# Step-size projection with a 48-column stationary operand, and two output blocks in the opening of the next product

## The chip, the cores and the metric

The kernel runs on one core of a Trainium2 chip. The metric is device time in microseconds (us) of one execution. The instruction streams of the engines (TensorE, VectorE, ScalarE, GpSimd, SyncE; in the profile PE, DVE, ACT, POOL, SP) run side by side, each in its own written order, and meet at semaphores.

## The reference, cut to what matters

One layer of a hybrid decoder over 1024 prompt tokens and 8 x 4 sample tokens, 1056 token columns in all. One input projection gives the inputs of three groups, one of which is a Mamba-2 scan (SSD) with 16 heads; each head has a step size per token:

```
proj = xf @ w_in.astype(f32)
rg_x, rg_gate, ssd_xbc, ssd_z, ssd_dt, xa_q, xa_gate = jnp.split(proj, offs, axis=-1)
dt = jax.nn.softplus(ssd_dt + ssd_dt_bias.astype(f32))
acum = jnp.cumsum(da, axis=2)
mix = jnp.concatenate([rg_out, ssd_out, xa_out], axis=-1) @ w_out.astype(f32)
```

`ssd_dt` is a product of 1056 tokens x 1024 channels with 1024 x 16 weights. `dt` and `acum` are needed by the scan alone, much later.

## The kernel before, in words

**Precision.** A float32 operand is split into a rounded part ("hi", type float32r, by an ACT copy) and the remainder ("lo", by a subtraction). A product w*x is taken as three matmuls, wh*xh, wh*xl and wl*xh (`split_product`, lines 606 to 608). `xh` and `xl` hold the split input for the whole kernel's projections. Each unit of 128 x 1024 weights is loaded by SyncE, rounded by ACT (`hi_units`, line 1062) and its remainder taken by GpSimd (line 530).

**Columns.** The 1056 tokens go in three thirds of 352 columns (c = 0, 1, 2), the 1024 contraction channels in 8 tiles (k = 0 to 7). One block of 128 outputs is therefore 3 x 8 x 3 = 72 matmuls, with a PSUM bank for each third: banks 0 to 2 or 3 to 5.

**Stages.** TensorE works through: R, the recurrent group (8 pairs of projections, gates at line 762), then the step-size projection `project(J_DT, ...)` at line 767, whose 16 outputs go to banks 0 to 2; then O0, the output product of the recurrent group (`out_project(0, U_ORG, 1, ...)`, line 786); then C (projections and convolutions for the scan), K (the scan), O1, X and the normalisation. At the end of a stage TensorE drains and signals (`leave_phase`), while ACT and DVE drain, signal and wait until all three have signalled (`end_phase`); GpSimd and SyncE wait for the three (`enter_after`).

**The opening of O0.** `out_project` has a parameter `wide`. Its first `wide` output blocks (ob) are computed together with k as the outer loop, so that the products of tile k, for all three thirds and all `wide` blocks, come after one wait for `mix_lo` of that tile. At k = 0 each third of each block also waits for its bank (`first_free`). For stage O0 that is `after_recurrence`: block 0 goes to banks 3 to 5 and waits for the last gate (`gate_used`), block 1 goes to banks 0 to 2 and waits for `proj_evac`, that is until the step-size projection has been copied out of these banks. The callback `after_step(n)` comes after each third n = 3*ob + c: for the opening blocks only when all of them are done. It holds two small pieces of TensorE work: at n = 10 (`D_BCAST`) a product that waits for `d_diag`, at n = 13 (`D_TURN`) nine transposes of `d_ts` that wait for `d_decay`.

**ACT in O0.** After the end of R: four DMA issues of `load_part` (line 1107), the rounding of the last four tiles of the recurrent output (`mix_hi_part`, line 1097), then `ssd_prelude(-1)`, which copies the step-size sums with their bias out of banks 0 to 2 into `d_ts` (line 1175) and signals `proj_evac` for each third, then one weight unit. Only then comes `out_steps`, which for each third q stores what DVE added, loads the next part, and at every third q rounds a weight unit; between them stand steps of the softplus and of the decay rows (`ssd_prelude(q)`).

**DVE in O0.** The last four remainders (`mix_lo_part`, line 1449), then `out_steps`: for each third q it waits for `out_ready`, adds the partial sum (line 1459) and does its own step of `ssd_prelude(q)`: at q = 0 the start of the softplus on `d_ts` (line 1396), at q = 1 a step that waits for ACT's Exp, at q = 3 one that waits for ACT's Ln, at q = 6 the nine cumulative sums (line 1535), at q = 7 the rows for `d_diag` (line 1554).

The step-size weights `d_w` (128 x 128 values: 8 tiles of 16 columns) are split into `d_wh` (ACT, line 1132) and `d_wl` (DVE, line 1472) near the start of the kernel, ahead of the preparation of the recurrence's parameters.

Of the kernel before, what the change touches and what calls it, by code (L numbers as in the profile page):

```python
# [23 lines left out]
F32 = mybir.dt.float32  # L24
F32R = mybir.dt.float32r
# [4 lines left out]
P = 128  # L30
# [95 lines left out]
def hybrid_step(nc, A, O):  # L126
    with ExitStack() as top:
# [3 lines left out]
        def sb(stack, name, shape, dt=F32):  # L131
            return stack.enter_context(nc.sbuf_tensor(name, shape, dt))
# [44 lines left out]

        with ExitStack() as c:
            d_w = sb(c, "d_w", [P, NT * NH])
            d_wh = sb(c, "d_wh", [P, NT * NH], F32R)  # L180
            d_wl = sb(c, "d_wl", [P, NT * NH], F32R)
            r_par = sb(c, "r_par", [P, NT, 8])
            r_der = sb(c, "r_der", [P, 3, NT])
            r_tmp = sb(c, "r_tmp", [P, 4, NT])
            r_state = sb(c, "r_state", [P, NT, NB * K1])
            r_h0 = sb(c, "r_h0", [P, NT, NB])
            r_w = sb(c, "r_w", [P, 2, 2 * P])
            r_xpad = sb(c, "r_xpad", [P, PADW + 1])
            r_u = sb(c, "r_u", [P, PADW + 1])
            r_th = sb(c, "r_th", [P, PADW + 1])  # L190
            r_v = sb(c, "r_v", [P, PADW + 1])
            r_a = sb(c, "r_a", [P, PADW + 1])
            r_t = sb(c, "r_t", [P, PADW + 1])
            r_g = sb(c, "r_g", [P, T])
# [407 lines left out]
        def _(pe):  # L602
# [7 lines left out]
            def project(j, wh, wl, m, bank_free, beside=lambda i: None):  # L610


                def product(c, k):
                    cols = slice(CW * c, CW * c + CW)
                    return split_product(bank[0:m, 3 * (j % 2) + c, 0:CW], wh[:, k * m:(k + 1) * m],
                                         wl[:, k * m:(k + 1) * m], xh[:, k, cols], xl[:, k, cols],
                                         k == 0, k == NT - 1)

                if j == J_RG:
                    for k in range(NT):  # L620
                        pe.wait_ge(x_lo, k + 1)
                        for c in range(3):
                            last = product(c, k)
                            if k == NT - 1:
                                last.then_inc(proj_ready, 1)
                    return
                for c in range(3):
                    bank_free(c)
                    for k in range(NT):
                        last = product(c, k)  # L630
                        if k < NT - 1:
                            beside(c * NT + k)
                    last.then_inc(proj_ready, 1)
                    beside(c * NT + NT - 1)
# [129 lines left out]

            pe.wait_ge(d_lo, 1)
            pe.wait_ge(proj_evac, 3 * NT)
            project(J_DT, d_wh, d_wl, NH, lambda c: None)
            leave_phase(pe)

            def ssd_prelude(n):  # L770
# [12 lines left out]

            def after_recurrence(ob, c):
                pe.wait_ge(*((proj_evac, 3 * NT + c + 1) if ob else (gate_used, 3 * (NT - 1) + c + 1)))
            out_project(0, U_ORG, 1, after_recurrence, ssd_prelude)
            leave_phase(pe)


# [261 lines left out]
        def _(act):  # L1051
# [77 lines left out]
                    hi_units(1)  # L1129
            hi_units(3)  # L1130
            act.wait_ge(dw_in, 96)
            fn(d_wh[:], d_w[:], ACT.Copy).then_inc(d_hi, 1)
            softplus_exp(0, r_tmp[:, 1, :])
            softplus_log(0, r_tmp[:, 2, :], r_tmp[:, 3, :])
            act.wait_ge(ident_in, 16)
# [32 lines left out]
            def ssd_prelude(q):  # L1168

                if q == -1:  # L1170
                    act.wait_ge(d_zero, 1)
                    act.wait_ge(dw_in, 96)
                    for c in range(3):
                        act.wait_ge(proj_ready, 3 * J_DT + c + 1)
                        fn(d_ts[0:NH, CW * c:CW * c + CW], bank[0:NH, 3 * (J_DT % 2) + c, 0:CW], ACT.Identity,
                           bias=d_hp[:, 0:1]).then_inc(proj_evac, 1)
                if q == 0:
                    act.wait_ge(d_in, 64)
                    own.did(fn(s_maskr[:], d_c1[:], ACT.Copy))
                    own.did(fn(s_smaskr[:], d_c2[:], ACT.Copy))  # L1180
                    own.did(fn(s_sel[:], d_c3[:].unsqueeze(2).to_broadcast([P, NH, HD]), ACT.Copy))
                    own.did(fn(s_nsel[:], d_c3[:], ACT.Copy, scale=-1.0))
                    own.did(fn(d_hp[:, 2:3], d_hp[:, 1:2], ACT.Exp))
                if q == 1:
                    softplus_exp(1, d_da[:])
                if q == 2:
                    softplus_log(1, d_acum[:], d_lw[:])
                if q == 7:
                    act.wait_ge(d_acum_ready, NC + 1)
                    act.wait_ge(const_set, 3)  # L1190
                    fn(s_acs[0:NH, :], d_acum[:], ACT.Copy).then_inc(d_hi, 1)
                    act.wait_ge(d_last, 1)
                    fn(d_el[:], d_al[:], ACT.Exp).then_inc(d_exp, 1)
                if q == 8:
                    act.wait_ge(d_rows, 1)
                    fn(d_ts[32:48, :], d_da[:], ACT.Exp).then_inc(d_decay, 1)
# [191 lines left out]
        def _(dve):  # L1388
# [80 lines left out]


            dve.wait_ge(d_hi, 1)
            tt_(d_wl[:], d_w[:], d_wh[:].bitcast(F32), ALU.subtract).then_inc(d_lo, 1)
            dve.wait_ge(rpar_in, 48)
            own.did(ts_(r_tmp[:, 0, :], r_par[:, :, 7], -1.0, None, ALU.mult))
            own.did(ts_(r_der[:, 1, :], r_par[:, :, 5], 0.5, None, ALU.mult))
# [40 lines left out]
            def ssd_prelude(q):  # L1516

                r = "p (c i) -> p c i"
                if q == 0:
                    dve.wait_ge(proj_evac, 3 * NT + 3)  # L1520
                    softplus_begin(d_ts[0:NH, :], d_da[:])
                elif q == 1:
                    softplus_add(1, d_da[:], d_acum[:])
                elif q == 3:
                    softplus_end(1, d_ts[0:NH, :], d_da[:], d_acum[:], d_lw[:], d_ts[0:NH, :])
                elif q == 4:
                    own.did(nc.vector.memset(d_ones, 1.0))
                    own.did(ts_(d_da[:], d_ts[0:NH, :], d_hp[:, 2:3], -1.0, ALU.mult, ALU.mult))
                    own.settle()
                elif q == 6:  # L1530
                    dve.wait_ge(d_in, 64)
                    for k in range(NTT):
                        m = min(P, T - k * P)
                        keep = d_keep[:, 0:Q] if k < NC else d_keep[:, Q:Q + ST]
                        nc.vector.tensor_tensor_scan(d_acum[:, k * P:k * P + m], keep, d_da[:, k * P:k * P + m], 0.0,
                                                     ALU.mult, ALU.add).then_inc(d_acum_ready, 1)
                    dve.wait_ge(d_acum_ready, NTT)
                    own.did(copy(d_al[:, 0:NC], d_acum[:, 0:SEQ].rearrange(r, i=Q)[:, :, Q - 1]))
                    own.settle()
                    copy(d_al[:, NC:16], sample(d_acum)[:, :, DS - 1]).then_inc(d_last, 1)  # L1540
                elif q == 7:
                    dve.wait_ge(d_last, 1)
                    for cols, al, i in ((slice(0, SEQ), d_al[:, 0:NC], Q), (slice(SEQ, T), d_al[:, NC:16], DS)):
                        last = tt_(d_da[:, cols].rearrange(r, i=i), al.unsqueeze(2).to_broadcast([NH, 8, i]),
                                   d_acum[:, cols].rearrange(r, i=i), ALU.subtract)
                        if i == Q:
                            own.did(last)
                    last.then_inc(d_rows, 1)
                    dve.wait_ge(d_hi, 2)
                    dve.wait_ge(const_set, 3)  # L1550
                    own.did(tt_(s_acs[32:48, :], d_acum[:], s_acs[0:NH, :].bitcast(F32), ALU.subtract))
                    dve.wait_ge(d_exp, 1)
                    dve.wait_ge(ident_in, 16)
                    tt_(d_dg, ident[0:NH, 0:NH].unsqueeze(1).to_broadcast([NH, 16, NH]),
                        d_el[:].unsqueeze(2).to_broadcast([NH, 16, NH]), ALU.mult).then_inc(d_diag, 1)
                elif q == D_BCAST + 2:
                    dve.wait_ge(d_bcast, 1)
                    copy(s_dec[:].rearrange("p a b -> p (a b)"), bank[:, 7, 0:16 * NH]).then_inc(d_free, 1)
                elif q == D_TURN + 1:
                    dve.wait_ge(d_turned, 1)  # L1560
                    own.did(copy(s_tok[:, 0:NC, :].rearrange("p a b -> p (a b)"), bank[:, 7, 0:NC * 48]))
                    own.did(copy(s_tok[0:ST, NC, :], bank[0:ST, 7, NC * 48:NTT * 48]))
# [384 lines left out]
```

## Time and profile before

| | |
|---|---|
| median of 3 runs | 1233.1 us (1231.5 to 1234.2) |
| the profiled execution, its own time | 1233.64 us |
| span in the profile | 1231.8 us |
| TensorE busy | 1194.5 us, 97% of the span |
| VectorE, ScalarE, GpSimd busy | 50%, 33%, 26% |
| mean granted TensorE clock | 0.987 of full speed |

Matmuls are pipelined: the duration shown for one is longer than the distance from its start to the start of the next, and the distance is what a matmul costs in a dense stream. Times in the timelines are us from the start of the span.

### The profile page before, as it was taken

What the parts mean: (1) busy time and instruction counts of PE and PEld (TensorE: products, weight loads), DVE (VectorE), ACT (ScalarE), POOL (GpSimd) and SP (SyncE); (2) the same over time, 40 slices, a digit from 0 to 9 for tenths busy, and PEclk for the clock granted to TensorE, in tenths of its full rate; (3) what the DMA queues carried; (4) which work ended last, traced back from release to release, by engine and by line L of the source; (5) the groups of instructions that cost most, each with busy time, mean ns of one, the idle gap of its engine ahead of it and who ended that gap; (6) DMA issues with size and microseconds to landing.
All of it is one profiled execution on the core that took longest, in us unless ns stands there. A gap on an engine that the chain in (4) does not pass through costs nothing.

```text
span 1231.8 us, 18044 instructions
## 1 busy us (share of the span) xinstructions
PE 1194.5 (97%) x7689; PEld 1120.6 (91%) x7689; DVE 614.3 (50%) x852; ACT 411.1 (33%) x629; POOL 326.0 (26%) x189
## 2 busy tenths in 40 slices
PE   7999999999999997999999999999999999999996
PEld 7889999799999997888799999999998889999995
DVE  6666666562157777799731448111002443454256
ACT  6556655541122323122143444111123332232124
POOL 1111211122122212354345562221220002123432
PEclk9999999999999997899999999999999999999998
DMA  7111110154411101121132323634200232334112
GB/s 267 56 39 44 45 51 18 35 167 130 130 52 52 35 18 40 53 87 69 65 142 103 126 78 129 191 112 161 69 18 35 103 132 91 148 143 163 47 54 88
DMA packets 43200, 110.46 MB, mean 90 GB/s; under 512 B 5344, under 2 KB 25712, under 8 KB 40688
## 3 DMA queue, kind: packets, MB, share of 16 engines
q1 hardware_dynamic: 26032, 87.67, 19.9%
q10 hardware_dynamic: 17088, 21.64, 5.9%
q8 instruction: 61, 1.00, 0.3%
q14 instruction: 19, 0.16, 0.0%
HBM read 89.19 MB, written 20.11 MB: 89 GB/s over the span
## 4 chain that ended last, share of the span: by engine, by line
PE 90%; DVE 4%; ACT 2%; SPq 1%; issue 1%; POOL 1%; ACTq 0%; DMA 0%; DVEq 0%
PE bank L606 24%; PE bank L608 23%; PE bank L607 23%; PE bank L970 2%; PE bank L981 2%; PE bank L762 2%; PE bank L867 1%; PE bank L874 1%; PE bank L861 1%; PE bank L832 1%; PE bank L815 1%; DVE c_y L1416 1%; PE bank L834 1%; PE bank L958 1%; ACT r_th L1153 1%
## 5 line engine op out<-in xcount | busy, mean ns | idle before, releaser
L606 PE MATMUL bank<-xh,whi 128*128 128x352 f32 x1248 | 406.9, 326 | 9.9 <-DVE wlo L1443 8.3
L530 POOL TENSOR_TENSOR wlo<-wraw,whi 128x1024 fp32r<-128x1024 f32 x84 | 212.7, 2535 | 728.1 <-ACT whi L1062 727.8
L607 PE MATMUL bank<-xl,whi 128*128 128x352 f32 x1248 | 400.9, 321 | 0.0
L608 PE MATMUL bank<-xh,wlo 128*128 128x352 f32 x1248 | 400.8, 321 | 0.0
L606 PEld LDWEIGHTS bank<-xh,whi 128*128 128x128 f32 x1248 | 234.8, 188 | 15.9 <-DVE wlo L1443 8.3
L607 PEld LDWEIGHTS bank<-xl,whi 128*128 128x128 f32 x1248 | 235.2, 188 | 0.9
L608 PEld LDWEIGHTS bank<-xh,wlo 128*128 128x128 f32 x1248 | 234.7, 188 | 0.0
L606 PE MATMUL bank<-o_mh,whi 128*128 128x352 f32 (+2 forms) x456 | 148.7, 326 | 0.8 <-POOL wlo L530 0.4
L608 PE MATMUL bank<-o_mh,wlo 128*128 128x352 f32 (+2 forms) x456 | 147.5, 323 | 0.0
L607 PE MATMUL bank<-ml,whi 128*128 128x352 f32 (+2 forms) x456 | 146.8, 322 | 0.0
L1062 ACT ACTIVATE whi<-wraw 128x1024 fp32r<-128x1024 f32 x87 | 91.8, 1059 | 128.7 <-DVE o_part L1459 103.8
L606 PEld LDWEIGHTS bank<-o_mh,whi 128*128 128x128 f32 x456 | 85.6, 188 | 2.8 <-issue 1.6
L607 PEld LDWEIGHTS bank<-ml,whi 128*128 128x128 f32 x456 | 86.0, 189 | 0.4
L608 PEld LDWEIGHTS bank<-o_mh,wlo 128*128 128x128 f32 x456 | 85.8, 188 | 0.0
L1459 DVE SCALAR_TENSOR_TENSOR o_part<-o_part,bank 128x352 f32<-128x352 f32 x48 | 24.7, 520 | 116.8 <-PE bank L608 102.7
L1416 DVE SCALAR_TENSOR_TENSOR c_y<-c_xpad,c_par,c_y 128x1080 f32<-128x1080 f32 (+2 forms) x39 | 71.9, 1842 | 1.4
L1449 DVE TENSOR_TENSOR ml<-mix,o_mh 128x1056 fp32r<-128x1056 f32 (+1 forms) x24 | 51.5, 2162 | 3.2 <-ACT o_mh L1097 3.2
L1416 DVE SCALAR_TENSOR_TENSOR r_u<-r_xpad,r_par,r_u 128x1080 f32<-128x1080 f32 x24 | 48.8, 2035 | 0.8
L1437 DVE SCALAR_TENSOR_TENSOR z_t<-z_t,bank 128x352 f32<-128x352 f32 x21 | 10.7, 519 | 72.2 <-ACT z_t L1085 72.2
L1745 DVE COPY b_q<-mix 128x256 f32<-128x256 f32 x1 | 0.3, 293 | 87.7 <-ACT mix L1068 87.7
L1218 ACT ACTIVATE c_t<-c_y 128x1080 f32<-128x1080 f32 (+2 forms) x13 | 13.5, 1037 | 88.4 <-DVE mix L1582 61.6
L606 PE MATMUL bank<-o_mh,o_wh 128*128 128x400 f32 (+1 forms) x120 | 39.3, 328 | 0.8 <-POOL o_wl L530 0.8
(264 smaller groups left out, 1737.1 us busy)
## 6 DMA issues: line engine op xcount, KB each, us to landing
wraw<-in_w_stream SPq DMA_DIRECT2D x92, 512.0 KB, 3.4
partial<-o_part ACTq DMA_DIRECT2D x48, 176.0 KB, 1.9
b_kv<-in_cache_k SPq DMA_DIRECT2D x8, 1024.0 KB, 4.7
b_kv<-in_cache_v SPq DMA_DIRECT2D x8, 1024.0 KB, 4.7
mix<-in_xT SPq DMA_DIRECT2D x8, 528.0 KB, 7.5
o_part<-in_xT ACTq DMA_DIRECT2D x24, 176.0 KB, 2.6
o_part<-partial ACTq DMA_DIRECT2D x24, 176.0 KB, 2.8
wraw<-in_h0T SPq DMA_DIRECT2D x8, 512.0 KB, 3.3
```

What stands on the lines that cost most here:

```text
L530: nc.gpsimd.tensor_tensor(lo_of(n), wraw[:, n % RAW, :], hi_of(n).bitcast(F32), ALU.subtract).then_inc(lo_done, 1)
L606: mm(out, lh, rh, start=first, stop=False)
L607: mm(out, lh, rl, start=False, stop=False)
L608: return mm(out, ll, rh, start=False, stop=last)
L762: mm(bank[:, 6 + w, 0:CV // 3], r_w[:, i % 2, w * P:(w + 1) * P], r_u[:, cols], start=True, stop=True).then_inc(rg_gates, 1)
L970: last = mm(bank[:, bk, j * P:(j + 1) * P], vm[:, m, i * P:(i + 1) * P], a_pt[:, 2 * (i // 2) + m, :], start=(m == 0), stop=(m == 1))
L981: last = mm(bank[:, bk, j * NM:(j + 1) * NM], mix[:, 2 * h + d, t * P:(t + 1) * P], kT[:, 2 * h + d, :], start=(d == 0), stop=(d == 1))
L1062: fn(hi_of(n), wraw[:, n % RAW, :], ACT.Copy).then_inc(hi_done, 1)
L1218: fn(c_t[:, cols], c_y[:, k % 2, cols], ACT.Tanh).then_inc(c_tanh, 1)
L1416: last = stt(o, src[:, part.start + k:part.stop + k], w(k), o, ALU.mult, ALU.add)
L1449: tt_(ml[:, k, cols], mix[:, k, cols], o_mh[s][:, mix_tile(s, k), cols].bitcast(F32), ALU.subtract).then_inc(mix_lo, 1)
L1459: stt(part, part, 1.0 if s else ALPHA, bank[:, 3 * ((q // 3 + 1) % 2) + q % 3, 0:CW], ALU.mult, ALU.add).then_inc(out_added, 1)
```

## The change

The stationary operand of the step-size projection becomes 48 columns wide: in each of the 8 tiles columns 0 to 15 are the rounded weights, 16 to 31 zeros and 32 to 47 the remainders. Each tile then takes two matmuls per third, against `xh` and against `xl`. PSUM rows 0 to 15 then hold wh*(xh + xl), rows 32 to 47 hold wl*(xh + xl). ACT copies both groups of rows out (the second into `d_lw`), `proj_evac` is signalled after the second, and DVE adds the two at q = 0. The O0 product is called with `wide` = 2.

```diff
@@ -177,8 +177,7 @@
             d_w = sb(c, "d_w", [P, NT * NH])
-            d_wh = sb(c, "d_wh", [P, NT * NH], F32R)
-            d_wl = sb(c, "d_wl", [P, NT * NH], F32R)
+            d_ws = sb(c, "d_ws", [P, NT, 48], F32R)
@@ -764,7 +763,12 @@
             pe.wait_ge(d_lo, 1)
             pe.wait_ge(proj_evac, 3 * NT)
-            project(J_DT, d_wh, d_wl, NH, lambda c: None)
+            for c in range(3):
+                for k in range(NT):
+                    for x in (xh, xl):
+                        last = mm(bank[0:48, 3 * (J_DT % 2) + c, 0:CW], d_ws[:, k, :], x[:, k, CW * c:CW * c + CW],
+                                  start=k == 0 and x is xh, stop=k == NT - 1 and x is xl)
+                last.then_inc(proj_ready, 1)
             leave_phase(pe)
@@ -783,7 +787,7 @@
             def after_recurrence(ob, c):
                 pe.wait_ge(*((proj_evac, 3 * NT + c + 1) if ob else (gate_used, 3 * (NT - 1) + c + 1)))
-            out_project(0, U_ORG, 1, after_recurrence, ssd_prelude)
+            out_project(0, U_ORG, 2, after_recurrence, ssd_prelude)
             leave_phase(pe)
@@ -1129,7 +1133,9 @@
             act.wait_ge(dw_in, 96)
-            fn(d_wh[:], d_w[:], ACT.Copy).then_inc(d_hi, 1)
+            dw = d_w[:].rearrange("p (k h) -> p k h", h=NH)
+            own.did(fn(d_ws[:, :, NH:2 * NH], dw, ACT.Copy, scale=0.0))
+            fn(d_ws[:, :, 0:NH], dw, ACT.Copy).then_inc(d_hi, 1)
@@ -1173,7 +1179,8 @@
                         fn(d_ts[0:NH, CW * c:CW * c + CW], bank[0:NH, 3 * (J_DT % 2) + c, 0:CW], ACT.Identity,
-                           bias=d_hp[:, 0:1]).then_inc(proj_evac, 1)
+                           bias=d_hp[:, 0:1])
+                        fn(d_lw[:, CW * c:CW * c + CW], bank[32:48, 3 * (J_DT % 2) + c, 0:CW], ACT.Copy).then_inc(proj_evac, 1)
@@ -1469,7 +1476,8 @@
             dve.wait_ge(d_hi, 1)
-            tt_(d_wl[:], d_w[:], d_wh[:].bitcast(F32), ALU.subtract).then_inc(d_lo, 1)
+            tt_(d_ws[:, :, 2 * NH:3 * NH], d_w[:].rearrange("p (k h) -> p k h", h=NH), d_ws[:, :, 0:NH].bitcast(F32),
+                ALU.subtract).then_inc(d_lo, 1)
@@ -1518,6 +1526,8 @@
                     dve.wait_ge(proj_evac, 3 * NT + 3)
+                    own.did(tt_(d_ts[0:NH, :], d_ts[0:NH, :], d_lw[:], ALU.add))
+                    own.settle()
                     softplus_begin(d_ts[0:NH, :], d_da[:])
```

## Rows read from the trace of the kernel before

**Rows 1.** The page: busy time of the engines; the chain that ended last, by engine:
```profile
PE 1194.5 (97%) x7689; PEld 1120.6 (91%) x7689; DVE 614.3 (50%) x852; ACT 411.1 (33%) x629; POOL 326.0 (26%) x189
PE 90%; DVE 4%; ACT 2%; SPq 1%; issue 1%; POOL 1%; ACTq 0%; DMA 0%; DVEq 0%
```

**Rows 2.** Timeline of PE (start, duration, what) about the step-size projection and O0:
```profile
229.30 0.32 PE L607 MATMUL bank<-xl,d_wh 128*16 128x352 f32 x1
...
240.50 0.32 PE L608 MATMUL bank<-xh,d_wl 128*16 128x352 f32 x1
241.09 0.40 PE L606 MATMUL bank<-o_mh,whi 128*128 128x352 f32 x1 [0.26 <-issue]
...
264.38 0.32 PE L606 MATMUL bank<-o_mh,whi 128*128 128x352 f32 x1
...
283.84 0.69 PE L773 MATMUL bank<-d_lw 16*128 16x256 f32 x2
```

**Rows 3.** Timeline of ACT from the end of R:
```profile
241.44 1.84 ACTq L1107 DMA_DIRECT2D o_part<-in_xT  x4
243.32 4.01 ACT L1097 ACTIVATE o_mh<-mix 128x1056 fp32r<-128x1056 f32 x4 [7.46 <-issue]
247.24 1.40 ACT L1175 ACTIVATE d_ts<-bank,d_hp 16x352 f32<-16x352 f32 x3
248.54 1.05 ACT L1062 ACTIVATE whi<-wraw 128x1024 fp32r<-128x1024 f32 x1
```

**Rows 4.** Timeline of DVE, end of R and first part of O0:
```profile
241.17 0.18 DVE L1512 SCALAR_TENSOR_TENSOR mix<-r_th,r_g 128x32 f32<-128x32 f32 x1
244.51 4.77 DVE L1449 TENSOR_TENSOR ml<-mix,o_mh 128x1056 fp32r<-128x1056 f32 x4 [3.16 <-ACT o_mh L1097]
251.99 0.52 DVE L1459 SCALAR_TENSOR_TENSOR o_part<-o_part,bank 128x352 f32<-128x352 f32 x1 [2.72 <-PE bank L608]
252.43 1.24 DVE L1396 SCALAR_TENSOR_TENSOR d_da<-d_ts 16x1056 f32<-16x1056 f32 x1
...
264.56 1.25 DVE L1405 TENSOR_TENSOR d_lw<-d_lw,d_acum 16x1056 f32<-16x1056 f32 x1
...
278.73 0.41 DVE L1554 TENSOR_TENSOR d_lw<-ident,d_el 16x256 f32<-16x256 f32 x1 [0.28 <-ACT d_el L1193]
```

**Rows 5.** Timeline of ACT between these:
```profile
255.73 0.20 ACT L1183 ACTIVATE d_hp<-d_hp 16x1 f32<-16x1 f32 x1
...
256.60 1.09 ACT L1089 ACTIVATE d_da<-d_da 16x1056 f32<-16x1056 f32 x1 [0.67 <-DMA partial<-o_part]
```

**Rows 6.** Timeline of PE, its longest idle stretch inside the kernel:
```profile
482.85 1.03 PE L815 MATMUL bank<-ident,mix 128*32 128x128 f32 x4 [6.29 <-DVE k_L L1635]
```

**Rows 7.** Windows of 1 us about it; third value from the end: granted PE clock:
```profile
479.00:480.00 1.00, 0.00 (x0) 0.00 (x0) 0.96 (x3) 0.00 (x0) 0.00 (x0) 0.99 0.79 185
480.00:481.00 1.00, 0.00 (x0) 0.00 (x0) 1.00 (x3) 0.52 (x1) 0.00 (x0) 0.50 1.09 332
...
493.00:494.00 1.00, 1.00 (x6) 0.81 (x6) 0.00 (x0) 0.18 (x1) 0.00 (x0) 0.68 0.00 0
```

**Rows 8.** Timeline of PE, its first matmuls after the start of the kernel:
```profile
8.27 0.66 PE L606 MATMUL bank<-xh,whi 128*128 128x352 f32 x1 [8.27 <-DVE wlo L1443]
8.73 0.49 PE L607 MATMUL bank<-xl,whi 128*128 128x352 f32 x1
...
12.46 0.32 PE L608 MATMUL bank<-xh,wlo 128*128 128x352 f32 x1
```

**Rows 9.** Timeline of all engines where the step-size weights are split:
```profile
20.05 0.29 ACT L1132 ACTIVATE d_wh<-d_w 128x128 fp32r<-128x128 f32 x1
...
20.22 2.41 POOL L530 TENSOR_TENSOR wlo<-wraw,whi 128x1024 fp32r<-128x1024 f32 x1 [18.34 <-ACT whi L1062]
...
20.37 2.40 DVE L1472 TENSOR_TENSOR d_wl<-d_w,d_wh 128x128 fp32r<-128x128 f32 x1 [1.76 <-ACT d_wh L1132]
```

**Rows 10.** Waits of PE (us in total, times, longest), the one behind the recurrence's parameters:
```profile
PE bank L762 <- DVE r_u L1416: 1.1, 1, 1.1
```

## The prediction

> **What bounds the kernel now.** I read the page first. TensorE is busy 97% of the span, and the chain that ended last runs through PE for 90% of it [rows 1]. DVE, ACT and GpSimd have half of their time or more free. So a matmul removed is worth its distance to the next one, and a wait put into TensorE's written order costs its whole length, unless TensorE waits anyway a little later. The second view is the timeline of PE about the two places that the change touches. The reader is to see that the stream is unbroken: the step-size projection runs to 240.50, the first output product starts at 241.09 and the third block at 264.38, and at 283.84 comes the small product that needs `d_diag` [rows 2]. The third view is the timelines of ACT and DVE over the same stretch, since the change makes TensorE meet them earlier. ACT leaves stage R at 241.44, just behind DVE's last operation at 241.17, and reaches the copies of the step-size sums at 247.24 only, because four DMA issues (1.84 us) and four roundings (4.01 us) stand ahead of them [rows 3, 4]. Today TensorE asks for these copies at its second output block, 72 matmuls after 241.09, at about 252.7, when they have been done for 4 us. That slack is what the change spends.
>
> **Projection shortened.** From the second matmul (229.30) to the last (240.50) are 70 distances, so 0.160 us each [rows 2]. 24 of 72 matmuls go: 24 x 0.160 = 3.84 us. The remaining ones stream the same 352 columns; their stationary operand has 48 columns for 16. I take the distance as unchanged, because the products with 128 stationary columns right behind run at (264.38 - 241.09) / 144 = 0.162 us [rows 2]; that difference bounds the cost at 48 x 0.002 = 0.1 us. So O0 starts at 241.09 - 3.84 = 237.25. The Trainium skill (TensorE: Matmul & The Clock Gate, section Back-to-back issue gap) gives an isolated gap of columns / 2.4 plus 2.5 ns, which would be 149 ns here; the trace shows 160, and by the page's figure the saving would be 3.6 us instead of 3.84. The measured distance decides.
>
> **Opening with two blocks: the new wait.** At k = 0 TensorE does the nine matmuls of block 0 (1.5 us, to about 238.8) and then, for the first third of block 1, waits for `proj_evac` of the step-size projection. The wait for `mix_lo` that the wider opening covers would not be binding first. Nothing that ACT waits for there gets earlier: the end of R is set by DVE at 241.17 plus its drain, and this chain runs over the last recurrence, not over the step-size projection. So the copies still start at 247.24. Each third now has two: three copies took 1.40 us with 0.53 for a single one, so one every 0.435 us, and the first pair ends at 247.24 + 0.435 + 0.53 = 248.2 (0.53 is 1.40 less two distances) [rows 3]. A copy of rows 32 to 47 to other partitions is not in the trace; by the nearest rows it costs 0.4 to 0.55, and I take 0.435. Block 1 starts at 248.25. TensorE stands idle for 248.25 - 238.8 = 9.45 us. Behind the waiting instruction is its whole stream, so all of it is lost.
>
> **The clock after it.** In its longest idle stretch before, 6.29 us up to 482.85, the granted clock fell from 1.00 to 0.50 (2.4 to 1.2 GHz) at 480, while PE was idle, and it came back at 493 only, in light work [rows 6, 7]. 9.45 us of idleness is longer, so I expect the fall here too. What a restart costs in dense work of 352 columns is shown at the start of the kernel: the first fourteen matmuls took from 8.27 to 12.46, 4.19 us, at a distance of 0.293 us from the second on; at the full clock they are 14 x 0.162 = 2.27 [rows 8]. The price of a cold restart is 1.9 us; bounds are 0 (no fall) and 6.5 (slow as long as in rows 7, 13 us at half speed). The three waits for the three thirds of block 1 are 0.87 us apart and three slow matmuls are 0.88, so they hide in it. The Trainium skill (same page, table under "Why this matters for your kernels") asks for no idle gaps between matmul bursts, as the clock drops behind them: a rule against this change, and the trace agrees by the fall at 480.
>
> **Where the third block starts.** Of the 144 matmuls of blocks 0 and 1, 135 are left at 248.25: 248.25 + 135 x 0.162 + 1.9 = 272.0, against 264.38. Less a few hundredths of rounding the delay is 7.5 us (-3.84 + 9.45 + 1.9). Remainders of tiles 4 to 7 are there at 249.3 (244.51 + 4.77, [rows 4]), before any k beyond 0, and cost nothing.
>
> **The second wait.** With `wide` = 2 all six sums of blocks 0 and 1 end together: the first third of block 0 ends 15 matmuls before the third block starts, at 269.5 instead of 251.8. DVE's first addition, with which the softplus and the decay rows begin, moves from 251.99 to 269.6, by 17.6 us. `d_diag` is ready at 278.73 + 0.41 = 279.14 today [rows 4], 4.7 us ahead of its use at 283.84. The chain in between is one of latencies, ACT and DVE handing over to one another, and keeps its length, with two corrections. DVE's new addition costs 1.25 us by its twin [rows 4], but ends at about 272.6, before ACT has finished its own q = 0 work (255.73 + 0.20 + 17.6 = 273.5) [rows 5]: no cost; were ACT free, 1.25. And ACT's wait of 0.67 for a DMA ahead of Exp [rows 5] may go, as the store has 2 us more of an idle queue: 0 to 0.67 gained, I take 0.35. `d_diag` is then ready at 279.14 + 17.6 - 0.35 = 296.4. TensorE arrives at 283.84 + 7.5 = 291.3 and waits 5.1 us. This is shorter than the 6.29 of rows 6 but longer than the idle time after which the clock had fallen there (from 476.6 to 480, rows 6 and 7), so I count a second cold restart, 1.9 us.
>
> **What costs nothing.** ACT's next weight unit is 1.3 us later than 248.54 [rows 3], needed at 272. The DMAs of `out_steps` come in a burst, but each is issued behind an addition that TensorE needs only 5 us later or more. At the transposes (n = 13) `d_decay` has 8 us to spare. The zero columns add 0.2 us to ACT at 20.05, ahead of the remainders; DVE's operation of 2.40 us there lies beside GpSimd's of 2.41, and ends with it [rows 9], so 0 to 0.3 us reaches TensorE's wait of 1.1 behind the recurrence's parameters [rows 10]. I take 0.1.
>
> **Sum.** -3.84 + 9.45 + 1.9 + 5.1 + 1.9 + 0.1 = 14.6. The profiled execution took 1233.64, its span 1231.8, so 1.8 lie outside the span and do not change. 1233.64 + 14.6 = 1248.2. The median of the runs is 0.5 below this execution: 1247.7. Behind O0 the waits of all engines are relative to TensorE, so nothing is given back.
>
> **Rivals.**
> - *Only the first wait.* If ACT's steps close up when all six sums are ready at once, `d_diag` comes by 291 and the second wait and its restart vanish: 1233.1 + 7.6 = 1240.7. Against it: the pieces between 251.99 and 279.14 wait for each other, not for sums, but for 0.67 us. 11%.
> - *Both waits, warm restart after the second.* 5.1 us of idleness may be too short: 1245.8. If neither restart is cold, 1243.9, plus 0.8 as three quick matmuls (0.48) no longer fill the 0.87 between two thirds, so 1244.7. Together 20%.
> - *A clock that stays low longer.* For it: 13 us at 0.50 in rows 7. Against: that was light work, and the dense start took 4.2. At 8 to 13 us low after each restart, 1252 to 1257. 7%.
> - *The other side, faster.* The first wait is worth nothing if the copies of the step-size sums are done by 242.6, that is the moment at which idleness has used up the 3.84 saved. Then the wider opening covers the wait for tile 4 that one block would meet (5.8 us after 237.25 it would need a remainder of 245.7), and what is left is -3.84 plus at most a small second wait: 1229.4. The place is ACT between 241.44 and 247.24, and it needs the copies ahead of the four roundings and DMA issues, where the program does not put them. 4%.
> - *The change doesn't shorten the projection*, as 48 columns take longer to load: a load that outlasts the 0.160 would do it, but loads of 128 columns sit in a stream of 0.162. It would also shorten the wait by as much, so the time is the same. No chance of its own.
>
> **How the numbers follow.** The forecast has 55%, its own range 1245.5 to 1250. With the rivals above (11, 20, 7, 4) 3% are left for what I have not seen. The range from 1240.5 to 1251.5 takes in the forecast, the first wait alone and the warm restarts, and leaves out the long low clock and the faster case. By 0.2% (2.5 us), about what a measurement of this kernel can tell from no change: faster 0.04, same 0.02, slower 0.94.
>
> **What would show it.** In the profile after: `d_ws` matmuls 0.160 apart, 48 of them, O0 from about 237.3; a PE row in O0 with an idle time of about 9.4 released by ACT's copy into `d_lw`; distances of 0.293 for some fourteen matmuls behind it and granted clock 0.50; the first O0 addition on DVE at about 269.6; ahead of the product that waits for `d_diag` an idle time of about 5, released by DVE's `d_lw` from `ident`; stages C to X unchanged but 14 us later. The forecast is wrong if the copies stand before 247 or the first idle time is under 5 us; wrong in its second half if `d_diag` is ready before TensorE arrives.

## The result, and the profile after

| | before | after |
|---|---|---|
| median (runs) | 1233.32 us (4) | 1249.14 us (4; 1246.98 to 1249.36) |
| ratio, 95% interval | | 1.0126 [1.0114, 1.0138] |
| profiled execution, span | 1233.64, 1231.8 | 1246.98, 1245.2 |
| mean granted TensorE clock | 0.987 | 0.981 |

The change made the kernel 15.8 us slower by the medians, 13.4 us by the two spans. The forecast was 1247.7.

The first view of after is the page. TensorE has 24 matmuls fewer and the same busy time, since some of them ran at the slow clock; the chain now passes through other engines for more of its time (compare [rows 1]):

```profile
PE 1195.0 (96%) x7665; PEld 1123.1 (90%) x7665; DVE 614.5 (49%) x853; ACT 412.7 (33%) x633; POOL 326.7 (26%) x189
PE 86%; DVE 5%; ACT 4%; issue 1%; DMA 1%; SPq 1%; POOL 1%; ACTq 0%; DVEq 0%
```

The waits of PE (engine, line, what it waited for: us in total, times, longest) name both new waits, 9.4 and 5.0 us, and between them two old ones that have not changed:

```profile
PE bank L605 <- ACT d_lw L1183: 9.4, 1, 9.4
PE bank L605 <- DVE wlo L1450: 8.3, 1, 8.3
PE bank L819 <- DVE k_L L1645: 7.6, 2, 6.3
PE bank L777 <- DVE d_lw L1564: 5.0, 1, 5.0
```

The timeline of PE answers to [rows 2]. O0 starts at 237.09 for 241.09, nine matmuls are done by 238.8, and the tenth has to wait until 248.22. With it seventeen matmuls are slow, most of them 0.293 us apart, until 253.54. At 297.14 comes the product that needs `d_diag`, and a second slow stretch:

```profile
236.51 0.32 PE L769 MATMUL bank<-xl,d_ws 128*48 128x352 f32 x1
237.09 0.40 PE L605 MATMUL bank<-o_mh,whi 128*128 128x352 f32 x1 [0.26 <-issue]
...
248.22 0.63 PE L605 MATMUL bank<-o_mh,whi 128*128 128x352 f32 x1 [9.44 <-ACT d_lw L1183]
248.65 0.49 PE L606 MATMUL bank<-ml,whi 128*128 128x352 f32 x1
...
253.54 0.32 PE L607 MATMUL bank<-o_mh,wlo 128*128 128x352 f32 x1
...
272.60 0.32 PE L605 MATMUL bank<-o_mh,whi 128*128 128x352 f32 x1
...
297.14 1.22 PE L777 MATMUL bank<-d_lw 16*128 16x256 f32 x2 [5.02 <-DVE d_lw L1564]
298.29 0.66 PE L605 MATMUL bank<-o_mh,whi 128*128 128x352 f32 x1
...
301.49 0.33 PE L607 MATMUL bank<-o_mh,wlo 128*128 128x352 f32 x1
```

Windows of 1 us show the granted clock (third value from the end) beside it. It fell while PE was idle, and came back in the windows that start at 253 and at 301:

```profile
242.00:243.00 1.00, 0.00 (x0) 0.00 (x0) 0.00 (x0) 0.00 (x0) 0.29 (x1) 1.00 0.76 206
243.00:244.00 1.00, 0.00 (x0) 0.00 (x0) 0.00 (x0) 0.83 (x1) 0.00 (x0) 0.60 1.02 318
...
253.00:254.00 1.00, 1.00 (x6) 1.00 (x6) 0.00 (x0) 0.00 (x0) 0.54 (x1) 0.78 0.00 0
...
294.00:295.00 1.00, 0.00 (x0) 0.00 (x0) 0.32 (x2) 0.96 (x1) 0.00 (x0) 0.70 0.78 260
...
301.00:302.00 1.00, 1.00 (x8) 1.00 (x7) 0.00 (x0) 0.00 (x0) 0.97 (x1) 0.88 0.79 256
```

The timeline of ACT answers to [rows 3]: the same order, 0.15 us earlier, and the copies now in pairs of which one takes 1.04 us:

```profile
241.29 1.84 ACTq L1111 DMA_DIRECT2D o_part<-in_xT  x4
243.17 4.00 ACT L1101 ACTIVATE o_mh<-mix 128x1056 fp32r<-128x1056 f32 x4 [7.46 <-issue]
247.08 0.53 ACT L1181 ACTIVATE d_ts<-bank,d_hp 16x352 f32<-16x352 f32 x1
247.62 0.45 ACT L1183 ACTIVATE d_lw<-bank 16x352 f32<-16x352 f32 x1
248.10 0.55 ACT L1181 ACTIVATE d_ts<-bank,d_hp 16x352 f32<-16x352 f32 x1
```

And the timeline of DVE answers to [rows 4]: the first addition at 270.37 for 251.99, and `d_diag` ready at 297.08 for 279.14:

```profile
270.37 0.52 DVE L1466 SCALAR_TENSOR_TENSOR o_part<-o_part,bank 128x352 f32<-128x352 f32 x1 [21.25 <-PE bank L607]
270.81 1.24 DVE L1529 TENSOR_TENSOR d_ts<-d_ts,d_lw 16x1056 f32<-16x1056 f32 x1
...
296.67 0.41 DVE L1564 TENSOR_TENSOR d_lw<-ident,d_el 16x256 f32<-16x256 f32 x1 [0.28 <-ACT d_el L1200]
```

### The profile page after: what moved, and what is told of

It is laid out like the page before. It is cut to its first block, busy times and chain, and to the rows that moved or that the text cites. A ratio compares the mean times of both kernels' runs of the same rounds, so it can differ in the third digit from the quotient of the medians.

```text
span 1245.2 us, 18001 instructions
## 1 busy us (share of the span) xinstructions
PE 1195.0 (96%) x7665; PEld 1123.1 (90%) x7665; DVE 614.5 (49%) x853; ACT 412.7 (33%) x633; POOL 326.7 (26%) x189
## 4 chain that ended last, share of the span: by engine, by line
PE 86%; DVE 5%; ACT 4%; issue 1%; DMA 1%; SPq 1%; POOL 1%; ACTq 0%; DVEq 0%
PE bank L605 23%; PE bank L607 22%; PE bank L606 22%; PE bank L974 2%; PE bank L985 2%; PE bank L761 2%; PE bank L871 1%; PE bank L865 1%; PE bank L878 1%; PE bank L836 1%; PE bank L819 1%; DVE c_y L1423 1%; PE bank L838 1%; PE bank L962 1%; ACT r_th L1159 1%
```

## The experiments

Each ratio is to the kernel before, run beside it on the same chip. The medians of the kernel before in these groups lie between 1233.04 and 1233.87 us, so kernels of different groups are compared by their ratios.

**One block in the opening again.** On the changed kernel:

```diff
-            out_project(0, U_ORG, 2, after_recurrence, ssd_prelude)
+            out_project(0, U_ORG, 1, after_recurrence, ssd_prelude)
```

> The changed kernel with one block in the opening of O0 instead of two; the 48-column projection, the paired copies and the addition on DVE stay. My theory (the loss is the second block's wait for the copies and what follows from it): O0 starts at about 237.1 as in the changed kernel, the wait of 9.4 us and the one of 5.0 are gone, and in their place stands one idle time of about 2.7 us, for the remainder of tile 4 (TensorE asks for it at 242.9, DVE has it at 245.6), too short to lower the clock. Time 1233.3 - 4.0 + 2.7 = 1232.0 us. Rival (the 48-column projection or its copies cost the time themselves): still well above the kernel before, 1240 or more.

Measured: 1233.33 us, ratio 0.9999 [0.9990, 1.0008]. Both long waits are gone, so the loss hangs on the number of blocks and not on the 48 columns. But the projection's 3.84 us bought nothing, 1.3 us less than I expected. In the timeline of PE the wait for tile 4 is 2.57 us, as expected; what I had excluded is the slow clock behind it:

```profile
246.52 0.66 PE L605 MATMUL bank<-o_mh,whi 128*128 128x352 f32 x1 [2.57 <-DVE ml L1456]
246.98 0.49 PE L606 MATMUL bank<-ml,whi 128*128 128x352 f32 x1
...
249.32 0.40 PE L605 MATMUL bank<-o_mh,whi 128*128 128x352 f32 x1
249.57 0.33 PE L606 MATMUL bank<-ml,whi 128*128 128x352 f32 x1
```

Ten matmuls took 3.05 us for 1.61, so the account is -3.84 + 2.57 + 1.44 = +0.2.

**That wait filled.** Fifteen matmuls without use ahead of it, in bank 6:

```diff
+                    if s == 0 and k == 4:
+                        pe.wait_ge(rg_tanh, 6 * NT)
+                        for _ in range(15):
+                            mm(bank[:, 6, 0:CW], whi[:, U_ORG % SLOTS, 0:P], xh[:, 0, 0:CW], start=True, stop=True)
                     pe.wait_ge(mix_lo, NT * s + k + 1)
```

> The 48-column projection with one block in the opening, and 15 matmuls whose results are not used (2.4 us) ahead of the wait for the remainder of tile 4, which was an idle time of 2.57 us with a slow restart behind it. My theory: the matmul behind starts at the same time but at the full clock, so the 1.4 us of the slow restart (ten matmuls in 3.05 us for 1.62) come back: 1233.3 - 1.4 = 1231.9 us. Rival (that kernel's missing gain is not the clock's): 1233.3.

Measured: 1232.32 us, ratio 0.9997 [0.9989, 1.0006]. By ratio it cannot be told from the kernel before, nor from 0.9999 of the unfilled one. The trace has what was expected: the matmul behind starts at 246.41, and the next ones stand 0.16 apart.

```profile
243.70 2.56 PE L664 MATMUL bank<-xh,whi 128*128 128x352 f32 x15
246.41 0.43 PE L605 MATMUL bank<-o_mh,whi 128*128 128x352 f32 x1
246.68 0.32 PE L606 MATMUL bank<-ml,whi 128*128 128x352 f32 x1
```

So the slow restart is shown to come from the idle time, but that its 1.4 us reach the end is not shown by this pair of times. The two profiles show where they stay: stage O0 is 1.4 us shorter than in the unfilled kernel (97.9 us for 99.4, table below), and what follows happened to be 1.2 us longer.

**Two blocks on the kernel before**, nothing else:

```diff
-            out_project(0, U_ORG, 1, after_recurrence, ssd_prelude)
+            out_project(0, U_ORG, 2, after_recurrence, ssd_prelude)
```

> The kernel before with nothing but two blocks in the opening of O0. My theory: TensorE is held until ACT's first copy ends at 247.8, whatever the length of the projection ahead of it, so the idle time is shorter (from 242.6, 5.2 us) but its end is almost the same: 5.2 + 1.9 for the clock + 5.1 for the second wait + 1.9 = 14.1, 1247.4 us, less than 2 us under the changed kernel: the matmuls saved buy nothing here. Rival 1 (the waits are lengths of their own and add up with the projection): 1249.1 + 3.8 = 1252.9. Rival 2 (it is the wide stationary operand): 1233.

Measured: 1247.65 us, ratio 1.0117 [1.0104, 1.0131]. Both rivals fall. The idle time is 5.12 us in place of 9.44, but it ends nearly at the same point, 248.04 for 248.22:

```profile
241.23 0.40 PE L606 MATMUL bank<-o_mh,whi 128*128 128x352 f32 x1 [0.29 <-issue]
248.04 0.63 PE L606 MATMUL bank<-o_mh,whi 128*128 128x352 f32 x1 [5.12 <-ACT d_ts L1175]
```

This one edit makes nearly the whole loss. With two blocks TensorE is tied to ACT's copies, and the four microseconds saved ahead of them only lengthen the wait.

**The copies first.** On the changed kernel:

```diff
+            ssd_prelude(-1)
             for n in range(PARTS):
                 load_part(n)
             for k in range(4, NT):
                 mix_hi_part(0, k)
-            ssd_prelude(-1)
```

> The changed kernel with ACT's copies of the step-size sums ahead of the four DMA issues and the four roundings. My theory: ACT then waits only for GpSimd's zeroing of d_ts (done at 242.3), the first pair is out at 243.3, and TensorE's first idle time falls from 9.4 to 4.7 us; the second stays at 5.0, as DVE's chain and TensorE's arrival move together. 1249.1 - 4.7 = 1244.4 us, or 1242 if the clock has not fallen by then. Rival (the first wait is for the remainders of tiles 4 to 7, which this edit makes later): no faster, 1249 or more.

Measured: 1245.35 us, ratio 1.0098 [1.0084, 1.0111], against 1.0126 of the changed kernel. The first idle time is 4.75 us (it ends at 244.14), so it was the copies that it waited for, not the remainders, which this edit makes later. The clock fell all the same. The gain is 3.8 us by the medians and 3.5 by the ratios, where 4.7 were expected. The second wait was 6.2 us in this profile: a DMA issue of 1.75 us at 273.34 stands in ACT's order ahead of the steps that `d_diag` needs, as in the repetition below.

**The product that needs `d_diag` three thirds later.** On the changed kernel:

```diff
-D_BCAST, D_TURN = 10, 13
+D_BCAST, D_TURN = 13, 16
```

> The changed kernel with the product that waits for d_diag at n = 13 and the transposes at n = 16 instead of 10 and 13. My theory: TensorE gets there at about 303, after d_diag (297.1), so the wait of 5.0 us and its slow restart (1.9) go, and nothing takes their place: 1249.1 - 6.9 = 1242.2 us. Rival (TensorE then runs into the bank waits, as DVE is as late with its additions): 1247 to 1249.

Measured: 1240.54 us, ratio 1.0058 [1.0044, 1.0072]. TensorE does not wait there any more, nor at a bank, so the second wait is a part of the loss by itself: 8.6 us by the medians, 8.4 by the ratios, where 6.9 were expected. Stage O0 is 6.7 us shorter than in the first profile of the changed kernel and 9.1 shorter than in the second, which has the longer second wait; the medians lie between.

```profile
249.23 0.63 PE L605 MATMUL bank<-o_mh,whi 128*128 128x352 f32 x1 [9.47 <-ACT d_lw L1183]
...
304.88 0.69 PE L777 MATMUL bank<-d_lw 16*128 16x256 f32 x2
```

**Both waits filled.** On the changed kernel, 56 unused matmuls ahead of the first wait and 28 ahead of the second:

```diff
+            def fill(n):
+                for _ in range(n):
+                    mm(bank[:, 6, 0:CW], whi[:, U_ORG % SLOTS, 0:P], xh[:, 0, 0:CW], start=True, stop=True)
             def after_recurrence(ob, c):
+                if ob == 1 and c == 0:
+                    pe.wait_ge(rg_tanh, 6 * NT)
+                    fill(56)
...
                 if n == D_BCAST:
+                    fill(28)
                     pe.wait_ge(d_diag, 1)
```

> The changed kernel with matmuls put into both waits whose results are not used: 56 of 352 columns ahead of the first (9.1 us) and 28 ahead of the second (4.5 us), into a bank that is free. Both idle times shrink to some tenths of a us, at the same end. My theory: the restarts are at the full clock, the distances right behind 0.162 us and not 0.293, and DVE and ACT see the same times else. By the rows of the changed kernel the first slow restart cost 1.4 us beyond the pace of the copies, the second 1.9: 1249.1 - 3.3 = 1245.8 us. Rival (the slow clock is covered by the waits, or is not due to the idle time): 1249.

Measured: 1246.63 us, ratio 1.0105 [1.0092, 1.0119]. That is 2.5 us under the changed kernel, where 3.3 were expected; the intervals of the two ratios overlap a little. The profile is clearer: stage O0 is 3.2 us shorter than in the first profile of the changed kernel (111.0 for 114.2). The end of the first wait stays where it was and the restart is quick, which leaves waits of 0.3 us between the pairs of copies to be seen:

```profile
238.90 9.18 PE L791 MATMUL bank<-xh,whi 128*128 128x352 f32 x56
248.42 0.43 PE L605 MATMUL bank<-o_mh,whi 128*128 128x352 f32 x1 [0.34 <-ACT d_lw L1191]
249.46 0.43 PE L605 MATMUL bank<-o_mh,whi 128*128 128x352 f32 x1 [0.29 <-ACT d_lw L1191]
```

**The changed kernel once more**, unedited.

> The changed kernel once more, unedited, for a second profile: its first profiled execution (1246.98 us) was 2.1 us under its three other runs. My theory: the projection and stage O0 are the same to some tenths of a us in every execution (idle times 9.4 and 5.0), and what varies is how long the granted clock stays low in the scan; a profile near 1249 should show more slow time behind 490 us than the first (23.8 us at 0.50). Rival: O0 itself varies, and an idle time or a restart is longer there. Median 1249.1 us by both.

Measured: 1249.76 us, ratio 1.0128 [1.0113, 1.0144]; the profiled execution had a span of 1248.8, 3.6 us above the first. My theory falls for half of it: O0 itself varies. The first wait is 9.46 us again, the second 6.64. Sixteen matmuls are slow behind it, for ten. The timelines of ACT and PE show where the longer wait comes from, one DMA issue of 2.10 us on ACT ahead of the weight unit that stands before the step with Ln:

```profile
277.73 2.10 ACTq L1111 DMA_DIRECT2D o_part<-in_xT  x1
279.93 1.06 ACT L1066 ACTIVATE whi<-wraw 128x1024 fp32r<-128x1024 f32 x1 [3.76 <-issue]
```
```profile
299.20 1.22 PE L777 MATMUL bank<-d_lw 16*128 16x256 f32 x2 [6.64 <-DVE d_lw L1564]
```

In the first profile the long issue (a row of 1.66 us at 277.93) is the next one, and lies beside that rounding. The wait and its restart are 2.4 of the 3.6 us. Another 0.4 lies ahead of O0 (it starts at 237.53 for 237.09), and about 1.0 in the scan: from the matmul behind its 6.29 us wait to the first projection after it, 127.3 us here (500.86 to 628.19), 126.3 in the first profile (498.00 to 624.28).

**Stage O0 and the rest, profile by profile.** By the timelines of PE, from the first matmul of O0 to the first of the next stage (the first against `xh` behind O0), and from there to the end of the span:

| kernel | O0 from | to | length | rest |
|---|---|---|---|---|
| before | 241.09 | 336.18 | 95.1 | 895.6 |
| changed, first and second profile | 237.09, 237.53 | 351.33, 354.18 | 114.2, 116.7 | 893.9, 894.6 |
| changed, one block | 237.92 | 337.30 | 99.4 | 894.1 |
| changed, one block, wait filled | 237.82 | 335.76 | 97.9 | 895.3 |
| before with two blocks | 241.23 | 350.31 | 109.1 | 894.0 |
| changed, copies first | 237.68 | 349.64 | 112.0 | 894.6 |
| changed, product later | 238.08 | 345.62 | 107.5 | 893.8 |
| changed, both waits filled | 237.36 | 348.36 | 111.0 | 896.3 |

The edits act on the length of O0. The rest, which none of them touches, varies by 2.5 us from profile to profile. That is why gains of 1 to 3 us are read here from the stage and not from the total time.

**The roundings ahead of the DMA issues.** On the kernel with 48 columns and one block, and on the kernel before as a control:

```diff
-            for n in range(PARTS):
-                load_part(n)
             for k in range(4, NT):
                 mix_hi_part(0, k)
+            for n in range(PARTS):
+                load_part(n)
             ssd_prelude(-1)
```

> The 48-column projection with one block in the opening, and on ACT the four roundings ahead of the four DMA issues. My theory: the remainder of tile 4 comes 1.8 us earlier, at 243.8, TensorE asks for it at 242.9, so the idle time of 2.7 us falls to 0.9, and the parts land in time for DVE or little later, which TensorE does not feel: 1233.3 - 4.0 + 0.9 = 1230.2 us. Rival (the DMA parts now come late and hold DVE, which holds the banks): 1232 or more.

> The kernel before with the same exchange on ACT alone. My theory: TensorE waits for nothing there, so nothing changes: 1233.3 us. Rival (the order on ACT is worth something by itself): 1231.5, and then as much of the gain of the other kernel is not the projection's.

Measured: 1229.83 us, ratio 0.9972 [0.9963, 0.9982], and 1233.05, ratio 0.9992 [0.9983, 1.0001]. The wait for tile 4 shrinks to 0.67 us, and nothing is slow behind it:

```profile
244.31 0.43 PE L605 MATMUL bank<-o_mh,whi 128*128 128x352 f32 x1 [0.67 <-DVE ml L1456]
244.58 0.32 PE L606 MATMUL bank<-ml,whi 128*128 128x352 f32 x1
```

Here the shorter projection pays: 3.84 saved, 0.67 given back, 3.2 us less than the control. The control alone gains nothing that can be told from no change. The issues and the roundings overlap in this order (the first rounding starts at 241.81, beside them), which brings ACT's copies forward too, in the control by 1.7 us (245.54 for 247.24).

**The waits of the scan filled.** From the slow restarts above came the question what the idle time of 6.29 us [rows 6] costs the scan. The edit puts 38 unused matmuls ahead of that wait and 7 ahead of a later one of 1.3 us. It was made on the kernel with 48 columns, one block and the roundings first, and on the kernel before:

```diff
                 else:
+                    for _ in range({1: 38, 3: 7}.get(e, 0)):
+                        mm(bank[:, 4, 0:CW], identr[:], xh[:, 0, 0:CW], start=True, stop=True)
                     pe.wait_ge(k_m, e)
```

> The kernel with the 48-column projection, one block in the opening and the roundings ahead of the DMA issues, and in the scan unused matmuls in TensorE's two waits for DVE: 38 (6.1 us) at step 1, 7 (1.1 us) at step 3. In the kernel before the granted clock is 0.50 from 480 to 493.7 and from 497 to 507.5, and TensorE is busy there from 482.85 on, with about 21 us at the slow clock. My theory: without idle times the clock stays up, and of these 21 us about a third comes back, since the instructions there are small and partly bound by their issue: 1229.8 - 6 = 1224 us, between 1221 and 1227. Rival (the clock also falls in the scan without idle time, or DVE's chain takes TensorE's place): 1229 to 1230.

> The kernel before with the same unused matmuls in the two waits of the scan. My theory: the same gain as beside it, 1233.3 - 6 = 1227 us (1224 to 1231), and less scatter between runs, as the slow stretch of the scan goes. Rival: 1233.

Measured: 1222.41 us, ratio 0.9923 [0.9908, 0.9938], and 1226.52, ratio 0.9948 [0.9935, 0.9962]. By the ratios the edit is worth 6.0 us on the first (from 0.9972), and 6.5 by the medians on the second. The first is the fastest kernel of the study. Both waits for `k_L` are gone from the list of PE's waits. From 480 to 510 the kernel before has the clock at 0.50 for some 24 us; one window of 5 us of it:

```profile
485.00:490.00 5.00, 5.00 (x37) 4.63 (x37) 2.35 (x9) 2.40 (x6) 1.43 (x2) 0.50 0.00 0
```

Of the windows of 5 us from 470 to 530, the kernel with the roundings first keeps all but one at 1.00,

```profile
480.00:485.00 5.00, 4.83 (x58) 4.07 (x58) 3.35 (x11) 4.29 (x10) 2.01 (x3) 1.00 0.06 24
485.00:490.00 5.00, 5.00 (x34) 4.34 (x34) 3.39 (x6) 1.51 (x2) 2.22 (x3) 0.66 0.02 5
490.00:495.00 5.00, 4.99 (x40) 4.52 (x39) 4.68 (x12) 0.77 (x1) 2.40 (x3) 1.00 0.00 0
```

and the other is lower in three. So part of the rival holds: the clock falls in this light work without such an idle time too, but by these windows it is at 0.50 for some 3 and 10 us, for 24 before:

```profile
485.00:490.00 5.00, 4.95 (x43) 4.65 (x42) 3.26 (x11) 2.22 (x6) 3.00 (x4) 0.69 0.02 3
490.00:495.00 5.00, 5.00 (x30) 4.31 (x30) 2.55 (x7) 1.51 (x2) 0.00 (x0) 0.50 0.01 2
495.00:500.00 5.00, 5.00 (x35) 4.79 (x34) 2.00 (x6) 0.26 (x1) 2.40 (x3) 0.79 0.00 0
```

## Why the prediction was right, point by point

- **Projection shortened, 3.84.** From the second `d_ws` matmul (229.15) to the last (236.51) are 46 distances of 0.160 us. O0 starts 4.00 us earlier, of which 0.15 is that the whole stream is so much earlier in this execution. The 48 columns cost nothing.
- **First wait, 9.45.** 9.44, with the end of the first pair at 248.07 for 248.2 forecast. The kernel before with two blocks and the copies first confirm what is waited for.
- **Clock after it, 1.9.** It fell, but the cost is larger: the third block starts at 272.60 for 272.0 forecast. Seventeen matmuls took 5.32 us (248.22 to 253.54) for 2.75, so the term is 2.6 us. Two sizes were off. A pair of copies takes 1.04 us and not 0.87, so the slow matmuls do not hide the copies' pace fully; and seventeen matmuls passed before the clock was back, not fourteen.
- **Second wait, 5.1.** 5.02 in the first profile, 6.64 in the second. Right as a mechanism (with the product three thirds later it is gone). That the first profile has it almost to the digit is partly luck: TensorE arrived at 292.12 for 291.3 and `d_diag` was ready at 297.08 for 296.4, both late by 0.7 to 0.8, as both stand behind the longer restart. DVE's new addition cost nothing there, as forecast: it ended at 272.05, ahead of ACT's step at 274.10. The burst of DMAs I had put at no cost. It was not free: in the second profile a long issue of it makes the wait 1.6 us longer, and I had left this term no spread.
- **Second restart, 1.9.** The product itself takes longer (to 298.29, 1.15 us for 0.62), which the forecast did not have, and ten matmuls take 3.0 for 1.6, where it had fourteen: together 1.9 us, so the match is a matter of two errors that cancel. In the second profile sixteen were slow, from 300.35 to 305.1, so 2.7 us.
- **Extra at the start, 0.1.** The operation on DVE was 2.20 us for 2.40 and ended with GpSimd's as before: 0.
- **Nothing given back.** The matmul behind the scan's long wait is 15.15 us later (498.00 for 482.85), the end of the span 13.4. From the matmul behind its long wait to the first projection after it, the scan took 127.5 us before (482.85 to 610.38), 126.3 in this execution and 127.3 in the other, so this is scatter and not a gain; the medians differ by 15.8. The forecast of 14.6 is 1.2 under that: 0.7 is the first restart, and the rest lies within what the second wait and its restart vary by.
- **The rivals.** "Only the first wait" (1240.7) is refuted by the 5.02 and 6.64; "warm restarts" (1244.7 and 1245.8) by the rows at 0.49. The kernel with both waits filled is that rival made real: with quick restarts it takes 1246.63. The rival on the faster side needed the copies by 242.6; they were there at 248.07. Its own first part, one wait covered by the wider opening, is measured by the kernel with one block: there the wait for tile 4 is 2.57 us, so two blocks spared 2.57 and a restart, and cost 9.44 and all that followed.

On the clock the Trainium skill (TensorE: Matmul & The Clock Gate, section "Why this matters for your kernels") warns of idle gaps between matmul bursts, behind which the clock is low. The trace agrees for both new waits, and the kernel with one block shows it for a gap of 2.57 us, which is shorter than the gaps that the section names; there the measurement decides.

## What to carry to other kernels

When matmuls are taken out ahead of a point where TensorE meets another engine, ask first by how much it was late there: this kernel had 4 us of slack at the copies and 4.7 at `d_diag`, and a reordering that asks for the copies 63 matmuls earlier, and delays the first sums, spends both. Computing several blocks together delays all their sums to one moment, and whatever chain hangs on the first sum starts that much later. In this kernel an idle time of TensorE from 2.57 us on cost its length plus a slow stretch behind it. Where the idle time can't be removed, matmuls without use in front of the wait can be worth their place: here 6.5 us in the scan, whose work is light, and 1.4 to 3.2 us of stage O0, where the work is dense.

## What was not expected of the hardware

- An idle time of 2.57 us was enough for the slow clock. The idle time after which it fell was not one number: by the windows of 1 us it fell about 4.4 and 2.3 us after the last matmul in the two waits of the changed kernel (from 238.8 to 243.2, from 292.1 to 294.4), 2.1 in the one of the kernel with one block (from 243.95 to 246.1), and 3.4 in the scan of the kernel before. Behind 0.67 us all matmuls were quick.
- After a restart, ten to eighteen dense matmuls of 352 columns were slow: ten and sixteen at the same place in two executions of the changed kernel, eighteen behind both waits with the copies first.
- One of a burst of ACT's DMA issues took 1.5 to 2.1 us for the usual 0.33 to 0.45. One that long stands in stage O0 in all five profiles of the 48-column kernel with two blocks, and in no other profile. What holds it was not tried.
- Copies out of PSUM on ACT that alternate in kind (with a bias from a tile, and without) come every 0.52 us, three alike every 0.435 [rows 3]. Which difference between the two kinds sets the pace was not tried.
- The new addition on DVE took 1.24 us in the changed kernel, where GpSimd was idle, 2.10 in the kernel with one block, and 3.44 with the roundings first. In these two it ran beside a remainder on GpSimd for 1.00 and 2.33 us, and ended 1.10 and 1.11 us behind it: nearly as if it had stood still until GpSimd was done. That cause was not tried.
